# The mixer's output projection begins with the short convolution's blocks, and its preparation moves into the z halves

### What does this kernel compute?

```python
def mixer(u, h0_f, h0_b, conv_conf, conv_sc, lp):
    ...
    y_ssd = rmsnorm(y.reshape(b, l, SSD_WIDTH) * jax.nn.silu(z), lp['ssd_norm'])
    v, gt = jnp.split(conf, 2, axis=-1)
    y_conf = jax.nn.silu(layernorm(conv_conf(v * jax.nn.sigmoid(gt), lp['conf_w'], lp['conf_b']), lp['ln_g'], lp['ln_b']))
    bg, cg, hh = jnp.split(sc, 3, axis=-1)
    y_sc = bg * conv_sc(cg * hh, lp['sc_w'], lp['sc_b'])
    return jnp.concatenate([y_ssd, y_conf, y_sc], axis=-1), s_f, s_b
...
        yx, _, _ = mixer(ux @ w_in[i], s_f, s_b, conv_along_rows, conv_along_cols, lp)
        x = gated_residual(x, yx @ w_out[i], norm_post[i, 1], mx[5], 1.0)
```

### Which lines change?

The squares of the scan's group, their sums in pairs, and the split of `ys` into high and low parts are issued within the z halves of `mix_in`. The first weight panel's two halves are split one loop step apart instead of together at the end. In `mix_out`, TensorE begins with a function `lead`: blocks 4 to 7 (the short convolution's) of both halves, then blocks 0 to 3 of half 0, the sums of squares, blocks 0 to 3 of half 1, and the broadcast of the norm's factors. Before, the sums stood after the third half. For this the parts and `y` have homes of their own (`M.xh`, `M.xl`, `M.conv_h`, `M.conv_l`, `M.y`), and the next block's first weight parts lie elsewhere (`Head.split`). In the tails, sums and factors on TensorE move by one to two blocks, and on VectorE one weight split moves ahead of the factors, and a sum of squares and the latent factors move back.

```diff
 class OutProduct:
-    def pe(self, pe, bank_free, before, ready):
+    def pe(self, pe, bank_free, before, ready, lead=None):
...
+            if lead and p == 0:
+                lead()
+                n += 2
+                continue
...
             def first_squares_after(k):
-                if k >= 5:
-                    self.square_sum_pe(pe, 0, k - 5)
+                if k >= 4:
+                    self.square_sum_pe(pe, 0, k - 4)
 
             def last_squares_after(k):
-                if k < 2:
-                    self.square_sum_pe(pe, 0, 2 + k)
-                elif k == 5:
+                if k == 0:
+                    self.square_sum_pe(pe, 0, 3)
+                elif k == 3:
                     self.factors_pe(pe, 0, 2)
 
             def latent_norm_after(step):
-                if step == 1:
+                if step == 2:
...
             root(0, 2)
-            shifted(0, 0, 2)
+            shifted(0, 0, 3)
             tile(1, 1)
-            shifted(0, 2, 4)
+            shifted(0, 3, 4)
...
-            head_lo(K, dve, K.nc.vector, 2, nth)
+            head_lo(K, dve, K.nc.vector, self.head, 2, nth)
+            head_lo(K, dve, K.nc.vector, self.head, 3, nth)
             factors(0, 2)
             tile_squares(1, 0)
             normed(0, 0)
             normed(0, 1)
-            head_lo(K, dve, K.nc.vector, 3, nth)
             low(0, 0)
-            tile_squares(1, 1)
             normed(0, 2)
             low(0, 1)
             normed(0, 3)
             low(0, 2)
+            tile_squares(1, 1)
             normed(0, 4)
-            factors(1, 1)
             normed(0, 5)
             low(0, 4)
+            factors(1, 1)
```

In `mix_in`, ScalarE's loop and then VectorE's:

```diff
-        split_ahead_act(K, act)
+            if n >= NH:
+                act.wait_ge(K.raw_full[0].sem, K.raw_full[0].own())
+                act.wait_ge(K.half_done.sem, K.half_done.own(NH + 1 - n))
+                ins = nc.scalar.activation(K.wh[:, n - NH, :, :], K.raw[:, 0, :, (n - NH) * P:(n - NH + 1) * P], ACT.Copy)
+                ins.then_inc(K.hi_done.inc(), 1)
+            if Z_AT + 3 <= n:
+                j = n - Z_AT - 3
+                act.wait_ge(K.z_used.sem, K.z_used.at(j + 1))
+                ins = nc.scalar.activation(M.y[:, j, 0:pn], M.xbc[:, j, p0:p0 + pn], ACT.Square)
+                ins.then_inc(K.square_ready[0].inc(), 1)
+            if Z_AT + 4 <= n < Z_AT + 8:
+                i = n - Z_AT - 4
+                act.wait_ge(K.dve_read.sem, K.dve_read.at(evacuated(Z_AT - 1, "dve")))
+                ins = nc.scalar.activation(M.conv_h[:, GRP_T + i, p0:p0 + pn], M.ys[:, i, p0:p0 + pn], ACT.Copy)
+                ins.then_inc(K.xh_ready.inc(), 1)
+        act.wait_ge(K.z_used.sem, K.z_used.at(Z_T))
+        ins = nc.scalar.activation(M.y[:, Z_T - 1, 0:pn], M.xbc[:, Z_T - 1, p0:p0 + pn], ACT.Square)
+        ins.then_inc(K.square_ready[0].inc(), 1)
...
                     ins.then_inc(K.ln_ready.inc(), 1)
+                split_ahead_dve(K, dve, (0,))
...
-        split_ahead_dve(K, dve)
+            if n in (Z_AT + 5, Z_AT + 7, Z_AT + 9):
+                pair_sums_dve(K, dve, M.y, part, (n - Z_AT - 5) // 2, 0)
+            if Z_AT + 5 <= n < Z_AT + 9:
+                i = n - Z_AT - 5
+                dve.wait_ge(K.xh_ready.sem, K.xh_ready.at(i + 1))
+                dve.wait_ge(K.dve_read.sem, K.dve_read.own())
+                ins = V.tensor_tensor(M.conv_l[:, GRP_T + i, p0:p0 + pn], M.ys[:, i, p0:p0 + pn],
+                                      r32(M.conv_h[:, GRP_T + i, p0:p0 + pn]), ALU.subtract)
+                ins.then_inc(K.xl_ready.inc(), 1)
+        split_ahead_dve(K, dve, (1,))
+        pair_sums_dve(K, dve, M.y, part, 3, 0)
```

In `mix_out`, TensorE and ScalarE (VectorE's part loses the same work):

```diff
-        def norm(n):
-            if n == 3:
-                pair_sums_pe(K, pe, y, tok, 0)
-                rstd_pe(K, pe, tn, 1, 0)
-        out.pe(pe, lambda pair: None, norm, {0: (K.xl_ready, 0), 4: (K.xl_ready, 8)})
+        def conv_blocks(half, blocks):
+
+            h, l, bank = M.conv_h, M.conv_l, K.bank[half][:, 0:tn]
+            for k in blocks:
+                if k < GRP_T:
+                    pe.wait_ge(K.xl_ready.sem, K.xl_ready.at(k + 1))
+                K.nc.tensor.matmul(bank, K.wh[:, half, k, :], h[:, k, t0:t0 + tn], start=k == GRP_T, stop=False)
+                K.nc.tensor.matmul(bank, K.wh[:, half, k, :], l[:, k, t0:t0 + tn], start=False, stop=False)
+                ins = K.nc.tensor.matmul(bank, K.wl[:, half, k, :], h[:, k, t0:t0 + tn], start=False, stop=False)
+            return ins
+
+        def lead():
+
+            pe.wait_ge(K.xl_ready.sem, K.xl_ready.at(0))
+            for half in range(2):
+                pe.wait_ge(K.act_read.sem, K.act_read.base - 1 + half)
+                pe.wait_ge(K.lo_done.sem, K.lo_done.at(half + 1))
+                conv_blocks(half, range(GRP_T, 8))
+            conv_blocks(0, range(GRP_T)).then_inc(K.half_done.inc(), 1)
+            pe.wait_ge(K.pair_ready[0].sem, K.pair_ready[0].at(0))
+            for i in range(4):
+                sums_pe(K, pe, y[:, 2 * i, :], (0, tn), 0, i == 0, i == 3)
+            conv_blocks(1, range(GRP_T)).then_inc(K.half_done.inc(), 1)
+            rstd_pe(K, pe, tn, 1, 0)
+
+        out.pe(pe, lambda pair: None, lambda n: None, {4: (K.xl_ready, 4)}, lead)
...
-        for i in range(8):
-            nc.scalar.activation(xh[:, 8 + i, t0:t0 + tn], conv(i), ACT.Copy).then_inc(K.xh_ready.inc(), 1)
-        for j in range(8):
-            ins = nc.scalar.activation(y[:, j, 0:tn], M.xbc[:, j, t0:t0 + tn], ACT.Square)
-            ins.then_inc(K.square_ready[0].inc(), 1)
-            if j == 3:
-                weight_hi(K, act, 0, 1, 0, 8, 2)
+        for i in range(GRP_T):
+            ins = nc.scalar.activation(M.conv_h[:, i, t0:t0 + tn], M.yc[:, i, t0:t0 + tn], ACT.Copy)
+            ins.then_inc(K.xh_ready.inc(), 1)
+        weight_hi(K, act, 0, 1, 0, 8, 2)
```

More of the change, by code:

```diff
@@ L74, with __init__ @@
 class Head:
-    def __init__(self, K, layer, which, u_at):
-        self.layer, self.which = layer, which
+    def __init__(self, K, layer, which, u_at, split):
+        self.layer, self.which, self.split = layer, which, split
         tag = f"{layer}{which}"
@@ L144, in split_ahead_act, with head_hi_act @@
         ins.then_inc(K.hi_done.inc(), 1)
-def head_hi_act(K, act, half):
-    slot, out = (0, K.ext_head) if half < 2 else (1, K.split)
+def head_hi_act(K, act, head, half):
+    slot, out = (0, head.split) if half < 2 else (1, K.split)
     act.wait_ge(K.raw_full[slot].sem, K.raw_full[slot].own())
@@ L152, in head_hi_act, with head_lo @@
     ins.then_inc(K.hi_done.inc(), 1)
-def head_lo(K, eng, compute, half, nth):
-    slot, out = (0, K.ext_head) if half < 2 else (1, K.split)
+def head_lo(K, eng, compute, head, half, nth):
+    slot, out = (0, head.split) if half < 2 else (1, K.split)
     eng.wait_ge(K.hi_done.sem, K.hi_done.at(nth + half + 1))
@@ L517, in head_pair_pe @@
 def head_pair_pe(K, pe, head, s, nth, after_step=None):
-    split, cols = K.ext_head, head_cols(s)
+    split, cols = head.split, head_cols(s)
     pe.wait_ge(K.lo_done.sem, K.lo_done.at(nth + 2))
@@ L839, in spare_half @@
             act.wait_ge(K.half_done.sem, K.half_done.at(self.halves + 2 * self.n_panels - 5 + half))
-            head_hi_act(K, act, half)
+            head_hi_act(K, act, self.head, half)
         def shifted(s, begin, end):
@@ L849, in act @@
                 act.wait_ge(K.mod_evac.sem, K.mod_evac.at(self.mod_group + 1))
-            head_hi_act(K, act, 0)
-            head_hi_act(K, act, 1)
+            head_hi_act(K, act, self.head, 0)
+            head_hi_act(K, act, self.head, 1)
         tile(0, 0)
@@ L943, in dve @@
         if self.held:
-            head_lo(K, dve, K.nc.vector, 0, nth)
+            head_lo(K, dve, K.nc.vector, self.head, 0, nth)
             tile_squares(0, 0)
-            head_lo(K, dve, K.nc.vector, 1, nth)
+            head_lo(K, dve, K.nc.vector, self.head, 1, nth)
         else:
@@ L1944, in mix_out @@
     t0, tn = tok
-    xh, xl = (K.place(f"{name}_{layer}", [16, TOK], WORK_AT + n * 16 * ROW_BYTES, F32R) for n, name in enumerate(("out_xh", "out_xl")))
-    y = K.place(f"mix_y_{layer}", [8, TOK], WORK_AT + 52 * ROW_BYTES)
+    y = M.y
     held = None
     if next_head:
-        held = K.place(f"ext_tail_{layer}", [2, 2, 8, P], WORK_AT + 32 * ROW_BYTES, F32R), (K.xl_ready, 16)
-    out = OutProduct(K, K.w_out[layer], (8, 8), MIX_ORDER, lambda k: xh[:, k, :], lambda k: xl[:, k, :],
-                     tok, tok, y, 0, 0, {0: (4, 1, 8)}, (layer, 2),
+        held = K.place(f"ext_tail_{layer}", [2, 2, 8, P], WORK_AT + 32 * ROW_BYTES, F32R), (K.xl_ready, 12)
+    out = OutProduct(K, K.w_out[layer], (8, 8), MIX_ORDER, lambda k: (M.xh if k < 8 else M.conv_h)[:, k % 8, :],
+                     lambda k: (M.xl if k < 8 else M.conv_l)[:, k % 8, :], tok, tok, y, 0, 0, {0: (4, 1, 0)}, (layer, 2),
                      lambda dve: post_gain_dve(K, dve, layer, 1, 1.0), next_head, held)
@@ L1954, in mix_out @@
```

(32 more changed lines are left out.)

### What does the profiler show before the change?

The page is one execution under the profiler, slowest core; times in us unless marked ns, Lnnn a source line. Parts: engine busy times, 40 slices in busy tenths (PEclk is TensorE's granted clock), DMA queues, the critical chain, the costliest instruction groups (busy, mean ns, idle before and its releaser), DMA issues. The chain is left out here.

```text
span 2167.9 us, 28865 instructions
## 1 busy us (share of the span) xinstructions
PE 2059.9 (95%) x11565; PEld 1734.8 (80%) x11565; DVE 1367.7 (63%) x2107; ACT 859.6 (40%) x1464; POOL 359.7 (17%) x315
## 2 busy tenths in 40 slices
PE   6999999999889989999999999999999978899998
PEld 4888787987556778888878898888889757889998
DVE  4888874558777553688777752223737779555444
ACT  3322322436455343422222342222235635544443
POOL 0111100134112400111110021111003433301210
PEclk9999999999999989999999999999999999999999
DMA  7555553313223213255555513332531334344553
GB/s 285 195 179 186 192 199 112 120 51 106 70 86 117 78 58 117 78 194 193 189 183 190 177 58 109 98 97 97 186 116 42 98 103 150 99 136 136 178 183 127
DMA packets 251091, 291.06 MB, mean 134 GB/s; under 512 B 9342, under 2 KB 211022, under 8 KB 250958
## 3 DMA queue, kind: packets, MB, share of 16 engines
q1 hardware_dynamic: 249927, 286.95, 40.0%
q10 hardware_dynamic: 1031, 2.28, 0.3%
HBM read 288.02 MB, written 1.18 MB: 133 GB/s over the span
## 5 line engine op out<-in xcount | busy, mean ns | idle before, releaser
L185 PE MATMUL bank<-uh,split 128*128 128x512 f32 (+1 forms) x2016 | 731.1, 363 | 21.3 <-ACT xbc_pad L1620 6.2
L186 PE MATMUL bank<-ul,split 128*128 128x512 f32 (+1 forms) x2016 | 713.1, 354 | 0.0
L187 PE MATMUL bank<-uh,split 128*128 128x512 f32 (+1 forms) x2016 | 712.8, 354 | 0.0
L115 DVE TENSOR_TENSOR split<-raw,split 128x1024 fp32r<-128x1024 f32 (+1 forms) x296 | 355.7, 1202 | 484.4 <-ACT split L106 477.1
L106 ACT ACTIVATE split<-raw 128x1024 fp32r<-128x1024 f32 (+1 forms) x280 | 289.7, 1035 | 765.9 <-PE bank L187 755.6
L185 PEld LDWEIGHTS bank<-uh,split 128*128 128x128 f32 x2016 | 383.3, 190 | 94.7 <-issue 25.4
L187 PEld LDWEIGHTS bank<-uh,split 128*128 128x128 f32 x2016 | 383.3, 190 | 52.8
L186 PEld LDWEIGHTS bank<-ul,split 128*128 128x128 f32 x2016 | 383.7, 190 | 52.1 <-issue 3.1
L249 DVE SCALAR_TENSOR_TENSOR mod_acc<-raw_mod,cond,mod_acc 128x512 f32<-128x512 f32 x448 | 329.1, 794 | 0.0
L1100 POOL TENSOR_TENSOR hl<-hf,hh 128x512 fp32r<-128x512 f32 (+1 forms) x88 | 131.4, 1493 | 790.9 <-ACT hh L1111 790.9
L185 PE MATMUL bank<-hh,split 128*128 128x512 f32 (+1 forms) x740 | 254.2, 343 | 2.5 <-DVE split L115 2.4
(11 more groups left out here) (247 smaller groups left out, 2344.4 us busy)
## 6 DMA issues: line engine op xcount, KB each, us to landing
raw_mod<-in_w_mod SPq DMA_DIRECT2D x128, 512.0 KB, 5.4
raw<-in_ffn_w_gate SPq DMA_DIRECT2D x44, 1024.0 KB, 5.3
raw<-in_ffn_w_up SPq DMA_DIRECT2D x44, 1024.0 KB, 5.1
raw<-in_w_in SPq DMA_DIRECT2D x40, 1024.0 KB, 5.1
raw<-in_ffn_w_down SPq DMA_DIRECT2D x32, 1024.0 KB, 4.8
raw<-in_w_out SPq DMA_DIRECT2D x16, 1024.0 KB, 4.7
raw<-in_ffn_w_down SPq DMA_DIRECT2D x16, 768.0 KB, 4.2
decay<-cum_rows SPq DMA_DIRECT2D x48, 256.0 KB, 3.6
```

The lines of the kernel that those rows point to most:

```text
L115: ins = K.nc.vector.tensor_tensor(wl[:, half, 0:kn, :], K.raw[:, slot, 0:kn, half * P:half * P + P], r32(wh[:, half, 0:kn, :]), ALU.subtract)
L185: K.nc.tensor.matmul(bank[:, 0:tn], wh[:, half, k, :], h, start=first and k == 0, stop=False)
L186: K.nc.tensor.matmul(bank[:, 0:tn], wh[:, half, k, :], l, start=False, stop=False)
L187: ins = K.nc.tensor.matmul(bank[:, 0:tn], wl[:, half, k, :], h, start=False, stop=last and k == kn - 1)
```

### What were the times without the change?

| what | before |
|---|---|
| median time, 3 runs (2170.77 to 2173.74) | 2171.79 us |
| time of the profiled execution | 2169.65 us |
| span of the profiled execution | 2167.9 us |
| TensorE matmuls (PE) busy | 2059.9 us, 95% |
| VectorE (DVE) busy | 1367.7 us, 63% |
| ScalarE (ACT) busy | 859.6 us, 40% |
| GpSimd (POOL) busy | 359.7 us, 17% |
| PE idle before the first output product, layer 0 and 1 | 4.72 and 4.71 us |
| PE idle, layer 0: for the norm's factors, for low parts of the scan's group | 0.57; 1.32 and 0.30 us |
| PE idle, layer 1: for the factors, a weight's low part, low parts of the scan's group | 0.55, 1.29, 2.12 us |
| PE idle, layer 1: for the last sum of squares | 2.0 us |
| PE idle in the tail after layer 0's mixer, products L529 for low parts | 2.7 (4 times) and 0.7 us |

### What happened to the run time?

Run time went down by 1.0%.

| | before | after |
|---|---|---|
| median time | 2171.28 us (2169.96 to 2173.74, 4 runs) | 2148.45 us (2148.24 to 2150.05, 4 runs) |
| ratio of the times | | 0.9895, 95% interval 0.9878 to 0.9912 |
| span of the profiled execution | 2167.9 us | 2146.5 us |
| PE busy | 2059.9 us | 2048.5 us |

The profile after, in the lines that answer to the earlier trace rows: the timeline of layer 0's seam (start us, duration, engine, line, tiles, idle time before).

What follows compares the result with a forecast made beforehand. TensorE was taken to set the pace, 95% busy, with ScalarE the limit in the second layer's seam. Gains of 8.5 + 4.5 + 0.5 = 13.5 us from 2171.8 gave 2158.3 us, range 2151 to 2167.

Steps and rivals of the forecast that it cites:

- the reordered tails ... I give them 0.5 us in all: Tails: the reordering moves waits of 0.2 to 2 us, given 0.5 us in all.
- The first seam's clock of 0.51: Layer 0's seam: after the 4.72 us pause the clock stands at 0.51 for 5.5 us, worth about 2.7 us.
- The seams' sum of 13 us: Both seams: about 8.5 us gained in the first layer and about 4.5 us in the second.
- The start: Output projection: first product needs only weight half 0, so it starts 3.9 us earlier in layer 0, 1.3 in layer 1.
- layer 1's 4.5 us: Second layer's seam: 1.3 us at the start, norm chain about 5 us earlier, 2.12 us wait moved; about 4.5 us.
- The slump after the pause most likely stays: Layer 0's seam: the low clock after the pause most likely remains, as a pause near 1 us is left.
- the later waits of layer 0 (0.57, 1.32 and 0.30 us): Layer 0's seam: norm sums come some 11 us of product earlier, so these waits should go, 2.2 us.
- their low clock: Layer 0's seam: the lowered clock of the later waits should go too, an estimated 2.5 us.
- The way to slower: Z halves: queued copies and squares hold TensorE up some 0.5 us in each of 16, lowering its clock; 2177 us, slower 0.04.

### Why was the prediction wrong?

The forecast was 13.5 us faster (2158.3 us, range 2151 to 2167); measured were 22.8 us (2148.45 us against 2171.28).

The main cause of the outcome: the change has two halves whose gains add up, and the reordered tails, taken as a footnote, were the larger one. A tail is the end of a block of the network: norm, residual and the next block's first products. A seam is the passage from the mixer's input projection to its output projection; there is one in each layer. With the tails reordered alone the kernel took 2158.35 us against 2171.76 (13.4 us faster), with the seams' change alone 2162.66 us (9.1 us faster). Together that is 22.5 of the 22.8 us.

- **The failed step: "the reordered tails ... I give them 0.5 us in all".** This term was put near nothing without a count. It was worth 13.4 us. The reordering acts in four tails, not one. In each, TensorE waited 1.88 us for the first low part, which stood on VectorE behind a weight split of 1.22 us that nobody needed yet; this pause became 0.30 us. With only VectorE and ScalarE reordered, the split's move among it, the pause lost 0.87 us; with only the norm's sums and factors earlier on TensorE, 0.72 us. The trace of before had these waits in the open: added up over the four tails they are 12.0 us of idle time, 7.5 of it in the first pauses. The change took 6.4 us of the 12.0 away.
- **The same step's second half: a pause costs more than itself.** The first seam's clock of 0.51 was priced, the tails' was not. Behind the tails' pauses PEclk (the granted clock as a share of full speed) was 0.83, 0.83, 0.66 and 0.66 over 10 us each. With throw-away matmuls in the pauses, and the order untouched, it was 1.00 four times and the kernel took 2162.41 us against 2171.43: 9.0 us, and nothing else that the traces show explains them but the clock. The 9.0 and the 6.4 us overlap and do not add up: at the low clock TensorE works through part of what it would otherwise wait out (before, a third wait of 0.72 us shows in two of the four tails only, those with the higher clock). The clock has two levels here, 2.4 and 1.2 GHz. The Trainium skill says of the price ("TensorE: Matmul & The Clock Gate", sections "Terms" and "HAM oscillation — how this bites in real kernels") that of the time spent at half rate, half is lost. This case agrees: by the windows the four tails stood at half clock for about 20 us, which is 10.2 us lost, and 9.0 were measured.
- **The seams' sum of 13 us was about right or somewhat high**: 9.1 us by the medians of the seams' change alone (its ratio allows 7 to 13), 12.5 us by matching the traces of before and after. The steps inside it met less well, so that the sum came near is in part luck. The start came 3.3 us earlier in layer 0 (3.9 forecast) and 0.9 in layer 1 (1.3 forecast); in both, a low part of the short convolution's group (`ys`), queued behind the weight split, ended the wait, which the sum had left out. Of layer 1's 4.5 us this start was the only term with a size; the trace shows 3.7 us there: the start, two later waits of 0.55 and 1.29 us that went, and one lowered stretch of the clock fewer.
- **"The slump after the pause most likely stays" was wrong for layer 0.** After a pause of 1.42 us the clock stood at 1.00 over the next 12 us, where it had been at 0.51 for 5.5 us; this gave back about 2.7 us. In layer 1, after a pause of 3.81 us, it was 0.50 over 5 us.
- **That the later waits of layer 0 (0.57, 1.32 and 0.30 us) should go was wrong, and that their low clock should go was right.** The first wait went; the others stood at 2.00 and 0.30 us, so 2.19 us became 2.30. The norm's mean squares came 16 us earlier, but the low parts only 9.1 us earlier, as on ScalarE a weight split that waits for TensorE stood between the first and the second tile (read from the timelines; no run moved that split). The low clock behind these waits (0.57 over 8 us and 0.66 over 5 us) went, and one new stretch came (0.72 over 6 us). Counted by PEclk, layer 0's seam lost 7.8 us to the clock before and 1.7 after. So of its 8.8 us, 3.3 are the earlier start, nothing came from the waits, and the rest, about 5.5 us, is the clock, for which 2.5 had been put down: 8.5 was forecast and 8.8 measured by luck. How much of the clock's part comes from the shorter pause itself no run isolates; a second trace with the same seam (the seams' change alone) has two lowered stretches behind it where this one has one.
- **The way to slower did not occur.** Over the z halves, between the tail before them and the seam, the time by which the kernel after is ahead, matmul by matmul, stays at 1.7 us in layer 0 and moves from 17.5 to 18.1 us in layer 1. The added squares and copies cost TensorE nothing that shows there. The 2177 us named for this way is not the sum of its terms: 16 halves at 0.5 us are 8 us, and no size was given for the clock.

### What carries over to other kernels?

Count how many times a reordered piece of code runs before calling it small, and look at what lies ahead of the thing waited for, in the queue of the engine that makes it: work that nobody needs yet (here a 1.22 us split) can be moved ahead of the chain that is waited for. Price a pause of TensorE with the clock behind it: where windows show PEclk under 1.00 after a pause, closing the pause can give both back, and a few throw-away matmuls in it may give back the second part alone (9.0 us here). Size such a filler by the trace, since a filler too long eats its gain, as at the seams.

### What was not expected of the hardware?

- Pauses as short as 1.88 us, each followed by waits of 0.45 and up to 0.72 us, were followed by a lowered clock in all four tails of the kernel before, and in all eight tails of the two other traces with the same order (PEclk 0.66 or 0.83 over 10 us).
- The same instructions with the same waits do not always get the same clock. With waits of 0.30, 0.17 and about 0.6 us, the tails' windows show 0.83, 0.83, 0.83 and 1.00 in the kernel after, and 1.00 four times where the tails were reordered alone. Across the runs the lowered clock got rarer as the pause got shorter: 12 tails of 12 at 1.88 us, 4 of 4 at 1.16, 3 of 4 at 1.01, 3 of 8 at 0.30, 0 of 4 with the pause filled. One trace's sum can thus be off by several microseconds (9.2 us for the tails in one pair of traces, 13.4 us by the medians of runs). How short a pause must be to be safe stays open.
- A 32-bit float matmul of 256 columns (both operands `f32` in the program, without the rounded type) runs as two matmuls of about 0.21 us: twenty calls appear as x40 and take 8.5 us.
